# Moving 25 taps of one depthwise convolution block from VectorE to GpSimd

## The diff under test

GpSimd computes taps 0 to 24 of the last channel block (c = 3), with one tensor_scalar for tap 0 and two tensor_tensor instructions (a product into `tap_out`, an addition into `c_f`) for each later one: 49 instructions over 128 x 512. VectorE keeps 99 of its 124 steps. The first ten calls on GpSimd stand one behind each of the ten Q iterations and hold nine instructions; calls for 15 halves stand ahead of the V stores, and the last 25 behind the memset of `q_bd`, which waits for the end of the V stage. VectorE takes blocks 0 and 1 alternating, then block 2, then waits for `taps_done` and adds taps 25 to 30 of block 3, at items 18 to 21 of attention. Its steps are now 10 in the GLU stage, 40 in Q and K, 27 in V and 22 in attention.

```diff
--- before.py
+++ after.py
@@ -30,8 +30,10 @@
 ALU = mybir.AluOpType
 AX_X = mybir.AxisListType.X
 
-CONV_GLU, CONV_QK, CONV_V = [6, 6, 5, 5], (2, 3), 4
-CONV_ATT = [1] * 18 + [0] * 14
+POOL_TAPS = 25
+
+CONV_GLU, CONV_QK, CONV_V = [4, 4, 2, 0], 2, 3
+CONV_ATT = [1] * 16 + [0, 0, 1, 1, 2, 2] + [0] * 10
 SPLIT_ATT = (12, 15, 22)
 LN_MEAN, LN_VAR = 22, 29
 
@@ -188,6 +190,7 @@
         sq = at("sq", [P, 2, T], F32, zone_sq + TB)
         prob = at("prob", [P, 2, S], F32, zone_sq)
         prob_s = at("prob_s", [P, 2, KS], F32, zone_sq)
+        tap_out = at("tap_out", [P, S], F32, zone_sq + 8 * S)
         assert 12 * S <= 3 * TB
 
         t_f = at("t_f", [P, 2, T], F32, zone_t)
@@ -254,7 +257,7 @@
 
         ps = ctx.enter_context(nc.psum_tensor("ps", [P, 8, 512], F32))
 
-        V_STEPS = CT * TAPS
+        V_STEPS = CT * TAPS - POOL_TAPS
         MIX_BANK, MIX_BANK_S = (2, 4, 5), (3, 6, 7)
         X_BANK = (0, 2, 6)
 
@@ -302,6 +305,7 @@
                                                                   sem("smax_done"), sem("sexp_done"), sem("sp_ready"))
         spT_done, spT_evac, spv_done = sem("spT_done"), sem("spT_evac"), sem("spv_done")
         gh_done, vhalf_done = sem("gh_done"), sem("vhalf_done")
+        taps_done = sem("taps_done")
         csum_done, vsum_done, gl_done, vns_ok = sem("csum_done"), sem("vsum_done"), sem("gl_done"), sem("vns_ok")
         head_ok, gain_ok = sem("head_ok"), sem("gain_ok")
         own_done, own_T, ats_ok = sem("own_done"), sem("own_T"), sem("ats_ok")
@@ -545,6 +549,26 @@
                 taps = conv_wT[:, c, 0:TAPS].rearrange("p (a b w) -> p a b w", a=1, b=1).broadcast_to([P, NB, NQ, TAPS])
                 pool.tensor_tensor(prod[c % 2][:, :, :, :], window, taps, ALU.mult).then_inc(prod_done, 1)
 
+
+            def conv_last(halves):
+                for u in range(half_step[0], min(half_step[0] + halves, 2 * POOL_TAPS)):
+                    tap, last = u // 2, c_f[:, CT - 1, NS:T]
+                    src = glu_p[:, CT - 1, tap:tap + S]
+                    if u == 0:
+                        link(pool.tensor_scalar(last, src, conv_wT[:, CT - 1, 0:1], vec[:, V_CB + CT - 1:V_CB + CT],
+                                                ALU.mult, ALU.add))
+                    elif tap and u % 2 == 0:
+                        link(pool.tensor_tensor(tap_out[:, :], src, conv_wT[:, CT - 1, tap:tap + 1].broadcast_to([P, S]),
+                                                ALU.mult))
+                    elif tap:
+                        add = pool.tensor_tensor(last, last, tap_out[:, :], ALU.add)
+                        if tap < POOL_TAPS - 1:
+                            link(add)
+                        else:
+                            add.then_inc(taps_done, 1)
+                half_step[0] += halves
+
+            half_step = [0]
 
             for m in range(4 * TT):
                 blk, t = m // TT, m % TT
@@ -566,18 +590,22 @@
                 pool.tensor_tensor(buf[:, :, 0:HD], buf[:, :, 0:HD],
                                    qk_gain[0:n, blk // 2:blk // 2 + 1, :].broadcast_to([n, 4, HD]), ALU.mult)\
                     .then_inc(nat_ready, 1)
-                if m >= 2 * TT:
+                if m < 2 * TT:
+                    conv_last(1)
+                else:
                     pool.wait_ge(nat_ready, m + 1)
                     h0 = 4 * (blk - 2)
                     dst = (o["k_sample"][0].rearrange("b q h d -> (b q) h d")[:, h0:h0 + 4, :] if t == 0 else
                            o["k_prompt"][0, 0, P * (t - 1):P * t, h0:h0 + 4, :])
                     pool.dma_start(dst, nat_buf[0:n, m % 3, :, 0:HD]).then_inc(k_stored[m % 3], 16)
+            conv_last(15)
             pool.wait_ge(nat_evac, 6 * TT)
             store(o["v_prompt"][0, 0].rearrange("(t p) h d -> p t (h d)", p=P), v_nat[:, 1:TT, :])
             store(o["v_sample"][0].rearrange("b q h d -> (b q) (h d)"), v_nat[0:NS, 0, :])
 
             pool.wait_ge(nat_done, 6 * TT)
             pool.memset(q_bd[:, :, :, :], 0.0).then_inc(bd_zero, 1)
+            conv_last(2 * POOL_TAPS)
 
             pool.wait_ge(conv_done, V_STEPS)
             pool.wait_ge(psum_red, CT)
@@ -1495,14 +1523,21 @@
             def conv(steps):
 
                 for u in range(next_step[0], min(next_step[0] + steps, V_STEPS)):
-                    tap, c = u % (2 * TAPS) // 2, 2 * (u // (2 * TAPS)) + u % 2
+                    if u < 2 * TAPS:
+                        tap, c = u // 2, u % 2
+                    elif u < 3 * TAPS:
+                        tap, c = u - 2 * TAPS, 2
+                    else:
+                        tap, c = POOL_TAPS + u - 3 * TAPS, 3
+                    if u == 3 * TAPS:
+                        dve.wait_ge(taps_done, 1)
                     if tap == 0:
                         dve.wait_ge(glu_done, c + 1)
                         dve.wait_ge(consts, 2)
                         dve.tensor_scalar(c_f[:, c, NS:T], glu_p[:, c, 0:S], conv_wT[:, c, 0:1],
                                           vec[:, V_CB + c:V_CB + c + 1], ALU.mult, ALU.add).then_inc(conv_done, 1)
                     else:
-                        dve.wait_ge(conv_done, u - 1)
+                        dve.wait_ge(conv_done, u - 1 if c < 2 else u)
                         dve.scalar_tensor_tensor(out=c_f[:, c, NS:T], in0=glu_p[:, c, tap:tap + S],
                                                  scalar=conv_wT[:, c, tap:tap + 1], in1=c_f[:, c, NS:T],
                                                  op0=ALU.mult, op1=ALU.add).then_inc(conv_done, 1)
@@ -1585,7 +1620,7 @@
                     split_lo(n, n)
                 if m in (2, 4):
                     sum_taps(m // 2 + 1)
-                conv(CONV_QK[m % 2] if m < 4 * TT else CONV_V if m < 6 * TT - 1 else 0)
+                conv(CONV_QK if m < 4 * TT else CONV_V if m < 6 * TT - 1 else 0)
 
 
             mx, rs, ri = soft[:, 0, :], soft[:, 1, :], soft[:, 2, :]
```

## What the kernel has to compute

```python
def conformer_conv(a_in, hist, conv_w, conv_b, ln_g, ln_b):
    val, gate = jnp.split(a_in, 2, axis=-1)
    glu = val * jax.nn.sigmoid(gate)
    full = jnp.concatenate([hist.astype(glu.dtype), glu], axis=1)
    out = lax.conv_general_dilated(
        full, conv_w[:, None, :].astype(glu.dtype), window_strides=(1,), padding='VALID',
        dimension_numbers=('NWC', 'WIO', 'NWC'), feature_group_count=D_A)
    out = out + conv_b
    y = jax.nn.silu(layer_norm(out, ln_g, ln_b))
    return y, full[:, -(CONV_WIDTH - 1):]
...
a_in, q, k, v, logf = ab_project(hp, wi, bf, qg, kg)
a_out, hist_p = conformer_conv(a_in, zero_hist, cw, cb, lg, lb)
att = fox_prompt(q, k, v, jnp.cumsum(logf, axis=1))
merged = jnp.concatenate([a_out, att.reshape(*att.shape[:2], D_B)], axis=-1)
xp = xp + merged @ wo
```

## The kernel as it stood

| what | before |
|---|---|
| median of 3 runs | 1321.99 us |
| profiled execution | 1321.99 us |
| its span | 1320.3 us |
| TensorE busy | 1266.1 us (96%) |
| VectorE busy | 626.0 us (47%) |
| ScalarE busy | 458.9 us (35%) |
| GpSimd busy | 165.3 us (13%) |
| convolution steps, 128 x 512, mean | 823 ns x120 |
| mean granted TensorE clock | 0.988 |

### One profiled run, no edit

How to read it: one execution, slowest core, us unless ns; L and a number is a source line. 1 busy time by engine, 2 the same in 40 slices (tenths; PEclk the granted TensorE clock), 3 DMA queues, 4 the chain that set the end, 5 groups by cost and what they waited for, 6 DMA issues and landing times.

```text
span 1320.3 us, 22854 instructions
## 1 busy us (share of the span) xinstructions
PE 1266.1 (96%) x9658; PEld 1206.1 (91%) x9658; DVE 626.0 (47%) x860; ACT 458.9 (35%) x725; POOL 165.3 (13%) x181
## 2 busy tenths in 40 slices
PE   6987899799999999999999999989999999999998
PEld 5987885456999999999999999989999999999998
DVE  5597698744353334243334444664533433432431
ACT  5624435544343123132133333533331321321321
POOL 3035740100210000000000222032000000000000
PEclk9998998899999999999999999999999999999999
DMA  5321231331242222222322222212222223222211
GB/s 152 99 78 37 82 122 42 96 115 33 94 129 86 75 96 97 79 81 95 96 80 81 96 92 69 96 37 80 81 97 96 69 92 96 95 65 94 97 65 68
DMA packets 111756, 113.17 MB, mean 86 GB/s; under 512 B 6415, under 2 KB 105883, under 8 KB 111664
## 3 DMA queue, kind: packets, MB, share of 16 engines
q1 hardware_dynamic: 110111, 107.50, 25.3%
q0 software_dynamic: 1472, 4.44, 1.2%
q10 hardware_dynamic: 88, 0.02, 0.0%
HBM read 107.21 MB, written 5.16 MB: 85 GB/s over the span
## 4 chain that ended last, share of the span: by engine, by line
PE 84%; DVE 7%; POOL 4%; issue 2%; ACT 2%; DMA 1%; SPq 0%; ACTq 0%; POOLq 0%; DVEq 0%
PE ps L656 75%; DVE c_f L1506 3%; PE ps L847 2%; POOL nat_buf L559 2%; PE ps L912 1%; POOL nat_buf L566 1%; DMA w_raw<-in_w_in_ab 1%; PE ps L825 1%; DVE w_lo L1430 1%; PE ps L802 1%; PE ps L838 1%; PE ps L886 1%; DVE prob L1603 1%; PE ps L940 1%; POOL A_lo L631 1%
## 5 line engine op out<-in xcount | busy, mean ns | idle before, releaser
L656 PE MATMUL ps<-A_hi,w_hi 128*128 128x272 f32 x1408 | 294.5, 290 | 7.3 <-DVE xT L1456 3.7
L656 PE MATMUL ps<-A_lo,w_hi 128*128 128x272 f32 x1408 | 292.6, 289 | 0.0
L656 PE MATMUL ps<-A_hi,w_lo 128*128 128x272 f32 x1408 | 291.5, 289 | 0.0
L1095 ACT ACTIVATE w_hi<-w_raw 128x1024 fp32r<-128x1024 f32 x180 | 189.0, 1051 | 265.2 <-DVE xT L1717 249.3
L656 PE MATMUL ps<-B_hi,w_hi 128*128 128x272 f32 x1280 | 265.9, 289 | 0.0
L656 PE MATMUL ps<-B_lo,w_hi 128*128 128x272 f32 x1280 | 264.9, 288 | 0.0
L656 PE MATMUL ps<-B_hi,w_lo 128*128 128x272 f32 x1280 | 263.9, 288 | 0.0
L656 PEld LDWEIGHTS ps<-A_hi,w_hi 128*128 128x128 f32 x1408 | 222.7, 190 | 9.7 <-ACT xT L1125 4.1
L656 PEld LDWEIGHTS ps<-A_hi,w_lo 128*128 128x128 f32 x1408 | 222.6, 190 | 0.0
L1430 DVE TENSOR_TENSOR w_lo<-w_raw,w_hi 128x1024 fp32r<-128x1024 f32 x180 | 220.3, 1224 | 3.8 <-ACT w_hi L1095 3.8
L656 PEld LDWEIGHTS ps<-A_lo,w_hi 128*128 128x128 f32 x1408 | 221.1, 190 | 0.0
(11 more groups left out here) (273 smaller groups left out, 1074.5 us busy)
## 6 DMA issues: line engine op xcount, KB each, us to landing
w_raw<-in_w_ff_up SPq DMA_DIRECT2D x64, 512.0 KB, 4.5
w_raw<-in_w_ff_down SPq DMA_DIRECT2D x64, 512.0 KB, 4.2
w_raw<-in_w_in_ab SPq DMA_DIRECT2D x20, 512.0 KB, 4.7
w_raw<-in_w_in_c SPq DMA_DIRECT2D x16, 512.0 KB, 3.9
w_raw<-in_w_out_ab SPq DMA_DIRECT2D x8, 512.0 KB, 4.4
k_pg<-in_cache_k SPq DMA_DIRECT2D x16, 256.0 KB, 3.2
v_pg<-in_cache_v SPq DMA_DIRECT2D x16, 256.0 KB, 3.4
w_raw<-in_w_out_c SPq DMA_DIRECT2D x8, 512.0 KB, 4.0
```

Source lines behind the costliest of these rows:

```text
L656: mm = pe.matmul(ps[:, 2 * s + half, 0:HALF], wt[:, j % 4, k, :], mv[:, k, half * HALF:(half + 1) * HALF], start=(k == 0 and at_ == 0), st ...
L1095: act.activation(w_hi[:, j % 4], w_raw[:, b % 2, :, P * (j % 2):P * (j % 2) + P], ACT.Copy)\
```

## On the chip

Change in run time: +1.3%.

The changed kernel took 1338.86 us (median of 4 runs, 1338.23 to 1340.92) against 1321.4 us: a ratio of 1.0132, with a 95% interval of 1.0117 to 1.0146. It is slower by about 17 us.

What follows compares the result with a forecast made beforehand. The prediction gave each of four stages its own limit: minus 6 us (attention starts earlier), plus 10 (attention slowed), plus 1 (TensorE's wait) is plus 5 against 1322 us, so 1327 us, between 1314 and 1340.

Steps and rivals of the forecast that it cites:

- The early gain: End of the GLU stage: ten VectorE steps go, so Q starts about 9 us earlier and attention about 6 us earlier.
- The Q loop: Q iterations: tap instructions outlast GpSimd's 1.18 us idle time, giving back 0.4 us in nine iterations, some 4 us.
- The V stage: V stage: TensorE is busy 23.78 of 24 us, so nine VectorE steps fewer bring nothing.
- Attention: Attention beside GpSimd's 25 tap instructions: 0.9 us on each of some 20 items, 18 us, idle time absorbing 8: loss 10 us.
- The late steps: Attention past item 22: three additions behind the last step reach there, and TensorE waits about 1 us.
- The other side: GpSimd's additions and VectorE's steps overlap with little harm, attention loses only 1 us, kernel takes 1317 us; faster given 0.34.

## Looking back

### Why the prediction was wrong

**Main cause.** The tap instructions on GpSimd slow VectorE where VectorE sets the time. With 46 of the 49 left out and every VectorE step in its new place, the kernel took 1317.16 us (0.9965 of the kernel before, 1323.11 us beside it) and not 1338.86 (1.0132): 22 us. Of this, 18.4 us lie between the end of the K stage (GpSimd's last scaling) and item 16 of attention's 32 (79.74 against 61.34 us). The rest lies ahead of it, where it can't be told closely: K ended at 172.4 to 173.3 us in three kernels with the instructions beside Q, and at 167.7 and 171.0 us in two without them. Put into the kernel before, where they relieve VectorE of nothing, the same instructions alone made it 2.0% slower.

**The early gain: right in kind.** The prediction had the Q stage start 9 us earlier for the steps taken from behind the GLU tiles, and attention 6 us earlier. It counted ten of these steps where the change moves twelve. The first Q scaling came 8.1 us earlier, and K ended 10.3 us earlier. A kernel with those steps done later on VectorE, and nothing on GpSimd, had 11.1 us, so GpSimd is not needed for this gain.

**The Q loop: too pessimistic.** It was to lose 4 us, since a tap instruction beside VectorE is longer than GpSimd's idle time of 1.18 us in each iteration, and K to gain 1. Both stages together took 80.5 us against 82.7, with ten VectorE steps fewer. In the kernel before with the tap instructions added and all its VectorE steps kept, both took 84.2 us, only 1.6 us more. Instructions of 1.04 and 1.28 us mostly filled idle time. The 1.18 us were also not all there was: three of the nine gaps in the Q iterations were 1.93 to 4.29 us.

**The V stage: the step that failed.** The prediction said that TensorE is busy 23.78 of 24 us there, so nine VectorE steps fewer bring nothing, and it carried the whole early gain through to attention. It priced the relief at nothing and had no term for the 15 instructions that GpSimd now runs beside V. VectorE was just as full, 23.44 of 24 us. Beside GpSimd it took 1.6 us for each step and not 0.66, so that its first maximum came 32.0 us behind K in place of 23.4, and TensorE waited 6.55 us for it through ScalarE. With these 15 instructions alone left out the kernel took 1329.29 us (ratio 1.0055 in place of 1.0132). That is about 10 us that the sum did not have; in the traces the V stage is 8.6 us longer.

**Attention: right mechanism, about the right size.** The forecast was a loss of 10 us up to item 18, from VectorE's steps and its shares (the division of the probabilities, on which every item waits) running slower beside GpSimd. From item 0 to 16 the loss was 11.3 us (47.7 against 36.4). With the 24 instructions beside attention left out, the kernel took 1328.74 us (ratio 1.0038, about 12 us less by the ratios), and these items took 37.9 us. The mean share went from 380 to 713 ns and the mean step from 745 to 1197 ns, 0.79 us an item where 0.9 was forecast; the maxima, which read PSUM, did not change. TensorE waited 12.0 us for shares in place of 5.2. The prediction had no term for TensorE's own speed: its granted clock was 0.65 there in place of 0.77, and it was busy 3.4 us more. GpSimd's taps ended at 244.3 us, ahead of item 16, so the wait for them cost nothing.

**The late steps: mis-sized.** For the six steps at items 18 to 21 the prediction had 1 us, a wait of TensorE for the three additions; there was no such wait. They cost 6.7 us: items 16 to 24 took 20.2 us in place of 15.0, the stretch behind 24.3 in place of 22.7. Each item waits there for VectorE's share, so a step put ahead of one delays TensorE: 3.5 us of the chain of waits from item 16 to 24 are these steps. TensorE's granted clock was 0.75 over these items in place of 1.00, and it was busy 4.5 us more with the same instructions. Leaving the six steps out, on top of GpSimd's instructions, restored 15.03 and 22.70 us and a clock of 1.00, at 1312.15 us.

The account up to the first page transpose: -10.3 until K ends, +20.0 until item 16, +5.1 until item 24, +1.6 behind it, together +16.4 us; the span grew by 16.2. Without GpSimd's instructions the 20.0 is 1.6. Against the terms of the prediction: -10.3 where it had -6, +8.6 in V where it had nothing, +11.3 in attention up to item 16 where it had +10, and +6.7 behind it where it had +1. The early gain that came out larger hid a part of the miss.

**The other side.** Named as the strongest way to a faster kernel was that the engines overlap with little harm, as GpSimd's short instructions do in Q. They don't: in V, VectorE's steps end 0.56 us behind each GpSimd instruction, one for one. The Trainium skill, in "SBUF — State Buffer", section "Who interferes with whom", says that a VectorE instruction with two SBUF inputs contends with a GpSimd instruction that reads SBUF, and that a reduce does not. This case's trace agrees on which ones suffer, with 1197 against 745 ns and 469 against 474 ns. The maxima read PSUM, so no run here tells of a reduce that reads SBUF. The page also says that the second to issue blocks fully. The turns in V are close to that, though not quite: a product, an addition and two steps took 3.14 us, while 1.04 and 1.27 us undisturbed and two steps at their undisturbed pace of 0.66 us add up to 3.63 us. Whether the difference is more than the starts and ends of instructions, no run here shows.

### What to carry to other kernels

Work that is moved to another engine has to be priced in every stage in which it then runs, at what it does to its neighbours there, and not only where it leaves; an engine that looks idle (GpSimd at 13%) is not free if its instructions slow one that is full (VectorE at 23.44 of 24 us). The Trainium skill says in "Perfetto Trace Analysis", section "Optimizing Scalar/DVE Operations", that moving operations between VectorE and GpSimd might not help; here it was 1.3% slower. To see the two halves apart, run the change with the moved instructions left out (0.9965), and the old kernel with them added (1.0199). A step put off to a place where TensorE waits for VectorE in every item gives its gain back: 12 steps moved from the GLU stage to attention gained 11 us and lost 10 in the traces, and the time was 0.9997 of the kernel before.

### What the runs showed of the hardware

- GpSimd over 128 x 512 float32 in SBUF: the product with a broadcast column took 1.04 us and the addition 1.27 us undisturbed, 1.37 and 1.62 us beside VectorE's steps in the V stage; VectorE does both in one step, one every 0.66 us. So a moved tap cost GpSimd 3.5 to 4.5 times what it saved VectorE.
- A run of VectorE steps that each wait for the one ahead took 0.79 us each, against 0.66 us with two blocks alternating.
- Six VectorE steps at items 18 to 21 of attention, 4.5 us of VectorE work, lowered TensorE's granted clock over items 16 to 24 (1.00 to 0.75) and in the stretch behind them (1.00 to 0.93), and eight value matrix products took 4.53 in place of 2.37 us.
